# Latent attention: the product with the values in front of the transposes of the newer unit in TensorE's order

## The chip, the cores and the metric

One core of a Trainium2 chip runs the whole program. The metric is the device time of one execution in microseconds (us); before the change it is 2594.33 us, the median of three runs (2593.98 to 2594.98).

## The reference

Two sequences of 1024 tokens, each 1024 wide, go through two layers of an encoder trunk. A layer normalises its input, projects it with one matrix, and hands the columns to four head groups; the gated results are concatenated, projected, normalised and added to the input. The change lies in group B, latent attention (sizes: 4 heads, 64 plus 32 columns per head for the scores, 64 for the values, blocks of 128 queries):

```
q  = rmsnorm(q_lat) @ w_q_up;  kv = rmsnorm(kv_lat) @ w_kv_up     # rotary part of q and k rotated
for each block of 128 queries, each head:
    sc = (q_nope @ k_nope.T + q_rot @ k_rot.T) * (64 + 32) ** -0.5    # 128 x 1024
    p  = softmax(sc)                                                  # over 1024 keys
    o  = p @ v                                                        # 128 x 64
yb = o * silu(gate)
```

## The kernel before, in words

A pass is one layer of one sequence; the program makes four passes, each with the same instructions. In a pass TensorE projects the chunks of the input matrix (line 570), then come windowed attention (group D), latent attention (group B), and the output projection (line 842). Float32 operands are split into a rounded high part and a low part ("hi" and "lo"), so a product is made of two or three matmuls.

Latent attention works through 32 units (`NB`), one per head and block of 128 queries: unit u is head u // 8, block u % 8. Two following units make a pair w, and the product with the values is made for a pair at a time. The engines do this for a unit:

- TensorE, `b_scores(u)`: six matmuls into one of two pairs of PSUM banks (line 791), once the exponential of unit u-2 has been read out of it.
- VectorE, `b_max(u)`: the maximum of each row (1505), then its scaled negative, `bnb` (1507).
- ScalarE, `b_exp(u)`: the exponential into `Pb` with its row sum (1136), with `bnb` as bias. VectorE, `b_recip(u)`: the reciprocal of the sum (1520).
- TensorE, `b_transpose(u)`: eight transposes of `Pb` in two halves (806). The first half waits for the exponential; each half waits for VectorE's low part of the same half of unit u-1, which has read the same bank.
- ScalarE, `b_hi(u)`: two copies into `PTb`, high part (1145). VectorE, `b_lo(u)`: two subtractions, low part (1221).
- TensorE, `b_out(w, half)`: for half 0 two transposes that spread the reciprocals of both units (821), then eight matmuls of values by `PTb` (826); for half 1 eight more. Half 0 waits first for `bo_ok` of pair w-2 (its bank has been read), then for the reciprocals, and after line 821 for the low parts of both units. Half 1 has no wait.
- ScalarE, `b_half(w)`: two copies out of that bank (1156, 1157). VectorE, `b_combine(w)`: three operations (1528, 1530, 1533) that end in `cat`; the last one raises `bo_ok`.

Each engine runs a list of instructions in order, written out by hand as a loop over i. For iteration i the lists are:

```
TensorE: b_scores(i), b_transpose(i-1), b_out of half i-3
ScalarE: b_hi(i-1), b_exp(i), at odd i b_half((i-5)//2)
VectorE: b_max(i), b_recip(i-1), b_lo(i-1), at even i b_combine((i-6)//2)
```

So the first half of pair w comes at the odd iteration i = 2w + 3, where `b_transpose(i-1)` is that of the even unit 2w + 2. Some iterations carry more. At i = 10 and 18 (new head) ScalarE splits keys ahead of its `b_hi`, and VectorE has two more operations behind its `b_combine` (1501, 1221); at 11 and 19 each engine splits queries. At 3 and 5 VectorE has one more operation of this kind. At i = 20, 22, 24 and 26 ScalarE and VectorE each split an output weight at the end of the iteration. At i = 33 TensorE makes a first part of the output projection in front of `b_out`.

Of the kernel before, what the change touches and what calls it, by code (L numbers as in the profile page):

```python
# [86 lines left out]
NB = HEADS * NT  # L87
# [31 lines left out]
def build(nc, x, w_in, w_out, w_q, w_kv, w_pw, par, g_pre, g_post, rel_bias, onehot, band, rope, y):  # L119
    with ExitStack() as ctx:  # L120
# [311 lines left out]
        with nc.Fori(0, L) as layer:  # L432
          with nc.Fori(0, S) as seq:
            with nc.Block() as block:
# [112 lines left out]
                def _(pe):  # L547
# [228 lines left out]
                    def b_scores(u):  # L776
                        h, i = divmod(u, NT)
                        if i == 0:
                            pe.wait_ge(q["k_lo"], h + 1)
                            pe.wait_ge(q["q_lo"], h + 1)  # L780
                            pe.wait_ge(q["qrope_ok"], h + 1)
                            pe.wait_ge(q["ko_ok"], 1)
                            pe.wait_ge(q["zero_ok"], 2)
                        if u < 2:
                            pe.wait_ge(*free_at(("bqn0", "bk0")[u]))
                        if u >= 2:
                            pe.wait_ge(q["be_ok"], u - 1)
                        Q, Kk, rows = ((Qe, Ke, NOPE + ROPE), (Qo, Ko, P))[h % 2]
                        for a, b in three:
                            for half in range(2):  # L790
                                last = mm(ps[:, 2 * (u % 2) + half, :], Q[0:rows, a, i * P:(i + 1) * P],  # L791
                                          Kk[0:rows, b, half * HALF:(half + 1) * HALF],
                                          start=((a, b) == (0, 0)), stop=((a, b) == (1, 0)))
                        last.then_inc(q["bs_mm"], 1)

                    def b_transpose(u):

                        pe.wait_ge(q["be_ok"], u + 1)
                        for half in range(2):
                            if u >= 1:  # L800
                                pe.wait_ge(q["bpt_lo"], 2 * u + half - 1)
                            else:
                                pe.wait_ge(q["kf2_ok"], 1)
                            for k in range(NT // 2):
                                col = half * HALF + k * P
                                last = tr(ps[:, 4 + half, k * P:(k + 1) * P], Pb[:, u % 2, col:col + P], ident[:, :])  # L806
                            last.then_inc(q["bt_mm"], 1)

                    def b_out(w, half):


                        h = 2 * w // NT
                        bank = ps[:, 6 + w % 2, :]
                        if half == 0:
                            if w >= 2:
                                pe.wait_ge(q["bo_ok"], w - 1)
                            elif w == 0:
                                pe.wait_ge(q["qf2_ok"], 1)
                            pe.wait_ge(q["br_ok"], 2 * w + 2)
                            for i in range(2):  # L820
                                tr(bank[:, 256 + i * P:256 + (i + 1) * P],
                                   brc[:, 2 * w + i:2 * w + i + 1].broadcast_to([P, P]), ident[:, :])
                            pe.wait_ge(q["bpt_lo"], 4 * w + 4)
                        for k in range(half * NT // 2, (half + 1) * NT // 2):
                            for part in range(2):
                                last = mm(bank[:, 0:256], Vb[:, k, h, :, :], PTb[:, w % 2, part, k, :],  # L826
                                          start=(k == 0 and part == 0), stop=(k == NT - 1 and part == 1))
                        if half:
                            last.then_inc(q["bo_mm"], 1)

                    def out_product(n, blocks):

                        if blocks[0] == 0:
                            pe.wait_ge(q["clo2"], n + 1)
                            if n >= 2:
                                pe.wait_ge(q["o2_ok"], n - 1)
                        for k in blocks:
                            if n == 0:
                                pe.wait_ge(q["wlo"], POS[f"w_out{k}"] + 1 - PRE)
                            for a, b in three:  # L840
                                for h in range(2):
                                    last = mm(ps[:, 2 * (n % 2) + h, :], catR[:, n % 2, a, k, :],  # L842
                                              woR[k][:, b, h * HALF:(h + 1) * HALF],
                                              start=(k == 0 and (a, b) == (0, 0)),
                                              stop=(k == KD - 1 and (a, b) == (1, 0)))
                        if blocks[-1] == KD - 1:
                            last.then_inc(q["o_mm"], 1)

                    pe.wait_ge(q["vb_lo"], NT)
                    for i in range(NB + 3):  # L850
                        if i < NB:
                            b_scores(i)
                        if 1 <= i <= NB:
                            b_transpose(i - 1)
                        if i == NB + 1:
                            out_product(0, (0, 1))
                        if i >= 3:
                            b_out(*divmod(i - 3, 2))


                    out_product(0, range(2, KD))
# [47 lines left out]
                def _(act):  # L909
# [152 lines left out]
                    def d_exp(u):  # L1062
                        n, kv = DU[u]
                        _, nk, _ = keys(n)
                        act.wait_ge(q["dm_ok"], u + 1)
                        if u >= 2:
                            act.wait_ge(q["dt_mm"], u - 1)
                        for g in range(2):
                            c, m = 2 * u + g, dnm[:, 2 * (u % 2) + g:2 * (u % 2) + g + 1]
                            act.activation(dex[:, c:c + 1], parT[:, P_SINK + 2 * kv + g:P_SINK + 2 * kv + g + 1],  # L1070
                                           ACT.Exp, bias=m)
                            last = act.activation(Pd[:, u % 2, g, 0:nk * P], ps[:, 2 * (u % 2) + g, 0:nk * P], ACT.Exp,  # L1072
                                                  bias=m, scale=D_SCALE, accum_out=dsm[:, c:c + 1])
                        last.then_inc(q["de_ok"], 1)

                    def d_hi(u):
                        n, kv = DU[u]
                        _, nk, _ = keys(n)
                        act.wait_ge(q["dt_mm"], u + 1)
                        if u >= 4:  # L1080
                            act.wait_ge(q["do_mm"], (u - 3) // 2 + 1)
                        act.activation(PTd[:, u % 3, 0, 0:nk * 2 * P], bank45[:, 0:nk * 2 * P], ACT.Copy).then_inc(q["dpt_hi"], 1)
# [130 lines left out]
                def _(dve):  # L1213
# [202 lines left out]
                    def d_max(u):  # L1416
                        n, kv = DU[u]
                        _, nk, _ = keys(n)
                        s2 = 2 * (u % 2)
                        dve.wait_ge(q["ds_mm"], u + 1)  # L1420
                        if u >= 2:
                            dve.wait_ge(q["de_ok"], u - 1)
                        own.add(dve.tensor_reduce(dmx[:, s2:s2 + 2], ps[:, s2:s2 + 2, 0:nk * P], AX.X, ALU.max))
                        own.wait()

                        stt(dnm[:, s2:s2 + 2], dmx[:, s2:s2 + 2], -D_SCALE, ngs[:, 2 * kv:2 * kv + 2],
                            ALU.mult, ALU.min).then_inc(q["dm_ok"], 1)
# [265 lines left out]
```

## Time and profile before

| | |
|---|---|
| time, median of three runs | 2594.33 us |
| time of the profiled execution | 2596.92 us |
| its span (first to last instruction) | 2595.3 us |
| TensorE, VectorE, ScalarE busy over the span | 90%, 63%, 40% |
| the granted TensorE clock, mean over the span | 0.961 |

Times inside the span are counted from its start; one pass takes about a quarter of it. In the profile "PE" is TensorE's matmul, "PEld" its load of the stationary operand, which overlaps PE, "DVE" VectorE, "ACT" ScalarE. A matmul's end is modelled, so a busy PE is not the same as PE at its peak; the starts of the load group tell better when one group of matmuls follows another. In the timeline a row merges like instructions in a sequence; what stands in brackets at its end is how long the engine had been idle before it, and what released it.

### The profile page before, as it was taken

The numbers are of one execution on the slowest core, as the hardware profiler recorded it, in microseconds if no ns is written. First come the engines' busy times: TensorE is split into PE (matmuls) and PEld (weight loads), VectorE is DVE, ScalarE is ACT, GpSimd is POOL, SyncE is SP. The second block draws the span as 40 slices with busy tenths as digits, with TensorE's granted clock in tenths as the row PEclk, the third lists the DMA queues.
The fourth block names the chain that finished last, engine by engine and source line by source line (L and its number), as shares of the span: only waits on it lengthen the run. The fifth ranks groups of instructions, "written<-read, shape, count | busy, mean of one in ns | idle before, by whom it ended". The sixth has DMA issues, their size and how long they took to land. (4 is left out here: it accounts for less than half of the span.)

```text
span 2595.3 us, 29980 instructions
## 1 busy us (share of the span) xinstructions
PE 2329.6 (90%) x11714; PEld 1940.3 (75%) x11714; DVE 1638.4 (63%) x2195; ACT 1036.4 (40%) x1756; POOL 107.5 (4%) x148
## 2 busy tenths in 40 slices
PE   5999978889799997888979999788897999978888
PEld 4888866768688886677868887677786888777777
DVE  4259477974325948797422694779643279478964
ACT  3211275762321127575322113757522211375742
POOL 1000010001000001000100001000010000200001
PEclk8999999999899999899989999999998999999999
DMA  4111000024111100003311110000422111000041
GB/s 172 57 37 57 29 1 17 1 88 157 67 52 49 49 21 9 9 9 118 127 66 49 45 49 21 17 1 17 154 82 74 49 45 53 9 17 1 25 163 73
DMA packets 39593, 138.67 MB, mean 53 GB/s; under 512 B 4976, under 2 KB 5488, under 8 KB 39440
## 3 DMA queue, kind: packets, MB, share of 16 engines
q1 hardware_dynamic: 39440, 136.61, 15.0%
q8 instruction: 98, 1.61, 0.3%
q14 instruction: 55, 0.45, 0.1%
HBM read 118.77 MB, written 17.83 MB: 53 GB/s over the span
## 5 line engine op out<-in xcount | busy, mean ns | idle before, releaser
L570 PE MATMUL ps<-hT,stat 128*128 128x512 f32 x4416 | 1013.2, 391 | 0.0
L570 PEld LDWEIGHTS ps<-hT,stat 128*128 128x128 f32 x4416 | 829.7, 188 | 174.2 <-issue 1.9
L842 PE MATMUL ps<-woR,catR 128*128 128x512 f32 x1536 | 359.3, 395 | 22.0 <-DVE catR L1221 13.3
L842 PEld LDWEIGHTS ps<-woR,catR 128*128 128x128 f32 x1536 | 291.1, 191 | 86.5 <-DVE catR L1221 14.1
L1295 DVE SCALAR_TENSOR_TENSOR accC<-uC,parT,accC 128x1024 f32<-128x1024 f32 x240 | 290.3, 1278 | 0.0
L1221 DVE TENSOR_TENSOR stat<-raw,stat 128x1024 fp32r<-128x1024 f32 x92 | 112.3, 1221 | 134.6 <-ACT stat L943 134.3
L806 PE MATMUL ps<-ident,Pb 128*128 128x128 f32 x1024 | 137.3, 277 | 58.6 <-ACT Pb L1136 58.0
L1136 ACT ACTIVATE Pb<-ps,bnb,rsq 128x1024 f32<-128x1024 f32 x128 | 154.5, 1207 | 86.5 <-DVE bnb L1507 86.4
L806 PEld LDWEIGHTS ps<-ident,Pb 128*128 128x128 f32 x1024 | 113.1, 140 | 97.6 <-ACT Pb L1136 91.6
L943 ACT ACTIVATE stat<-raw 128x1024 fp32r<-128x1024 f32 x92 | 97.0, 1054 | 215.3 <-PE ps L570 215.0
L949 ACT ACTIVATE th<-ps 128x1024 f32<-128x1024 f32 x40 | 41.1, 1028 | 338.0 <-PE ps L570 338.0
L1221 DVE TENSOR_TENSOR PTb<-ps,PTb 128x512 fp32r<-128x512 f32 x256 | 163.2, 679 | 16.2 <-ACT PTb L1145 15.2
L1505 DVE TENSOR_REDUCE bmx<-ps 128x1 f32<-128x1024 f32 x128 | 156.1, 1219 | 16.1 <-PE ps L791 14.3
L1145 ACT ACTIVATE PTb<-ps 128x512 fp32r<-128x512 f32 x256 | 139.0, 595 | 46.9 <-PE ps L806 45.9
L826 PE MATMUL ps<-PTb,Vb 128*128 128x256 f32 x1024 | 154.8, 295 | 0.0
L826 PEld LDWEIGHTS ps<-PTb,Vb 128*128 128x128 f32 x1024 | 131.9, 193 | 0.0
L1204 ACT ACTIVATE junk<-ps 128x1024 f32<-128x1024 f32 x32 | 32.9, 1028 | 232.3 <-PE ps L842 232.3
L791 PE MATMUL ps<-Ke,Qe 96*128 96x512 f32 x384 | 110.4, 429 | 14.8 <-DVE Qo L1221 14.8
L1250 DVE SCALAR_TENSOR_TENSOR cat<-th,ps 128x1024 f32<-128x1024 f32 x24 | 29.3, 1222 | 142.7 <-ACT th L949 142.6
L1587 DVE TENSOR_SCALAR oss<-oss 128x1 f32<-128x1 f32 x32 | 4.9, 154 | 163.9 <-ACT junk L1204 163.9
L570 PE MATMUL ps<-hT,statE 128*128 128x512 f32 x384 | 97.6, 414 | 9.5 <-DVE hT L1221 9.5
L791 PEld LDWEIGHTS ps<-Ke,Qe 96*128 96x128 f32 x384 | 76.5, 211 | 30.7 <-issue 16.4
(193 smaller groups left out, 2823.6 us busy)
## 6 DMA issues: line engine op xcount, KB each, us to landing
raw<-w_in SPq DMA_DIRECT2D x103, 512.0 KB, 3.3
raw<-w_out SPq DMA_DIRECT2D x32, 512.0 KB, 3.3
y<-xs SPq DMA_DIRECT2D x32, 512.0 KB, 2.6
xs<-x SPq DMA_DIRECT2D x20, 512.0 KB, 4.1
xs<-y SPq DMA_DIRECT2D x20, 512.0 KB, 4.1
xd<-y SPq DMA_DIRECT2D x12, 512.0 KB, 10.0
xd<-x SPq DMA_DIRECT2D x8, 512.0 KB, 9.9
xp<-y SPq DMA_DIRECT2D x6, 512.0 KB, 3.7
```

The lines of the kernel that those rows point to most:

```text
L570: last = mm(ps[:, 2 * (c % 2) + h, :], w[:, a, k, :], hT[:, b, k, h * HALF:(h + 1) * HALF], start=(k == 0 and (a, b) == (0, 0)), stop=(k = ...
L791: last = mm(ps[:, 2 * (u % 2) + half, :], Q[0:rows, a, i * P:(i + 1) * P], Kk[0:rows, b, half * HALF:(half + 1) * HALF], start=((a, b) == ...
L806: last = tr(ps[:, 4 + half, k * P:(k + 1) * P], Pb[:, u % 2, col:col + P], ident[:, :])
L826: last = mm(bank[:, 0:256], Vb[:, k, h, :, :], PTb[:, w % 2, part, k, :], start=(k == 0 and part == 0), stop=(k == NT - 1 and part == 1))
L842: last = mm(ps[:, 2 * (n % 2) + h, :], catR[:, n % 2, a, k, :], woR[k][:, b, h * HALF:(h + 1) * HALF], start=(k == 0 and (a, b) == (0, 0)) ...
L943: act.activation(dst, src, ACT.Copy).then_inc(q["whi"], 1)
L949: return act.activation(th[:, :], src, ACT.Tanh, scale=0.5).then_inc(q["th_ok"], 1)
L1136: act.activation(Pb[:, u % 2, :], pair(u), ACT.Exp, bias=bnb[:, u:u + 1], scale=rsq[:, u % NT:u % NT + 1], accum_out=bsm[:, u:u + 1]).then ...
L1145: act.activation(PTb[:, w % 2, 0, half * NT // 2:(half + 1) * NT // 2, u % 2 * P:(u % 2 + 1) * P], ps[:, 4 + half, :].rearrange("p (k t) - ...
L1221: return tt(dst, a, hi.bitcast(F32), ALU.subtract)
L1295: conv.add(stt(accC[:, j, :], uC[:, j, int(t):int(t) + T], w, accC[:, j, :], ALU.mult, ALU.add))
L1505: own.add(dve.tensor_reduce(bmx[:, u:u + 1], pair(u), AX.X, ALU.max))
```

## The change

In the loop over i of TensorE's latent attention, `b_transpose(i-1)` moves from behind `b_scores(i)` to the end of the iteration, behind `b_out`. Nothing else is touched: no wait, no tile and no other engine's list.

```diff
                     for i in range(NB + 3):
                         if i < NB:
                             b_scores(i)
-                        if 1 <= i <= NB:
-                            b_transpose(i - 1)
                         if i == NB + 1:
                             out_product(0, (0, 1))
                         if i >= 3:
                             b_out(*divmod(i - 3, 2))
+                        if 1 <= i <= NB:
+                            b_transpose(i - 1)
```

## Rows read from the trace of the kernel before

**Rows 1.** Page, costliest groups: line, engine, tiles, count | busy us, mean ns | idle before, releaser.

```profile
L806 PE MATMUL ps<-ident,Pb 128*128 128x128 f32 x1024 | 137.3, 277 | 58.6 <-ACT Pb L1136 58.0
```

**Rows 2.** Stretches: us, busy us of PE, PEld, DVE, ACT, POOL; PEclk, DMA, GB/s.

```profile
461.00:558.00 97.00, 85.59 (x559) 73.00 (x559) 91.46 (x168) 73.63 (x130) 0.00 (x0) 0.98 0.09 29
502.00:516.00 14.00, 10.50 (x66) 8.88 (x65) 12.58 (x21) 10.23 (x19) 0.00 (x0) 0.93 0.00 1
528.00:552.00 24.00, 20.58 (x140) 17.84 (x139) 23.14 (x45) 18.51 (x33) 0.00 (x0) 1.00 0.25 89
```

**Rows 3.** Line 821 over the span: idle us and times before it, by releaser.

```profile
  DVE cat L1533: 4.3, 16
```

**Rows 4.** Timeline, regular pair, first pass: start us, us, engine, line, tiles, count [idle, releaser].

```profile
483.04 1.27 DVE L1221 TENSOR_TENSOR PTb<-ps,PTb 128x512 fp32r<-128x512 f32 x2
...
484.43 0.86 PEld L806 LDWEIGHTS ps<-ident,Pb 128*128 128x128 f32 x8 [0.76 <-ACT Pb L1136]
...
485.19 1.09 ACT L1145 ACTIVATE PTb<-ps 128x512 fp32r<-128x512 f32 x2 [0.81 <-PE ps L806]
485.46 1.21 DVE L1505 TENSOR_REDUCE bmx<-ps 128x1 f32<-128x1024 f32 x1
485.58 0.19 PEld L821 LDWEIGHTS ps<-ident,brc 128*128 128x128 f32 x2 [0.29 <-DVE cat L1533]
...
486.69 1.24 PEld L791 LDWEIGHTS ps<-Ko,Qo 128*128 128x128 f32 x6
```

**Rows 5.** Timeline, the regular pair after it.

```profile
489.86 1.27 DVE L1221 TENSOR_TENSOR PTb<-ps,PTb 128x512 fp32r<-128x512 f32 x2
...
491.38 0.99 PEld L806 LDWEIGHTS ps<-ident,Pb 128*128 128x128 f32 x8
...
492.27 1.09 ACT L1145 ACTIVATE PTb<-ps 128x512 fp32r<-128x512 f32 x2 [0.94 <-PE ps L806]
492.53 1.23 DVE L1505 TENSOR_REDUCE bmx<-ps 128x1 f32<-128x1024 f32 x1
...
494.04 1.20 ACT L1136 ACTIVATE Pb<-ps,bnb,rsq 128x1024 f32<-128x1024 f32 x1 [0.68 <-DVE bnb L1507]
...
496.15 1.09 ACT L1145 ACTIVATE PTb<-ps 128x512 fp32r<-128x512 f32 x2
```

**Rows 6.** Timeline, unit 1 and 2: high part, low part, next exponential.

```profile
443.89 1.08 ACT L1145 ACTIVATE PTb<-ps 128x512 fp32r<-128x512 f32 x2 [0.75 <-PE ps L806]
...
444.52 1.29 DVE L1221 TENSOR_TENSOR PTb<-ps,PTb 128x512 fp32r<-128x512 f32 x2 [0.27 <-ACT PTb L1145]
444.86 1.21 ACT L1136 ACTIVATE Pb<-ps,bnb,rsq 128x1024 f32<-128x1024 f32 x1
```

**Rows 7.** Timeline: the maximum of unit 5, that of unit 31, the last exponential.

```profile
453.12 1.23 DVE L1505 TENSOR_REDUCE bmx<-ps 128x1 f32<-128x1024 f32 x1 [0.28 <-PE ps L791]
...
557.32 1.23 DVE L1505 TENSOR_REDUCE bmx<-ps 128x1 f32<-128x1024 f32 x1
...
558.83 1.20 ACT L1136 ACTIVATE Pb<-ps,bnb,rsq 128x1024 f32<-128x1024 f32 x1 [0.81 <-DVE bnb L1507]
```

**Rows 8.** Timeline, the two later head changes: units 10 and 11, 17 to 22.

```profile
475.44 1.22 DVE L1501 CAST Qe<-qrR 32x2048 fp32r<-32x2048 f32 x1
...
477.83 1.21 DVE L1505 TENSOR_REDUCE bmx<-ps 128x1 f32<-128x1024 f32 x1
...
501.01 1.20 ACT L1136 ACTIVATE Pb<-ps,bnb,rsq 128x1024 f32<-128x1024 f32 x1 [0.56 <-DVE bnb L1507]
...
504.20 1.08 ACT L1145 ACTIVATE PTb<-ps 128x512 fp32r<-128x512 f32 x2
...
510.03 1.23 DVE L1505 TENSOR_REDUCE bmx<-ps 128x1 f32<-128x1024 f32 x1
...
515.13 2.25 PEld L791 LDWEIGHTS ps<-Ke,Qe 96*128 96x128 f32 x6
...
519.43 1.23 DVE L1505 TENSOR_REDUCE bmx<-ps 128x1 f32<-128x1024 f32 x1
```

## The prediction

> **What bounds the kernel now.** The whole-span shares mix stages, so I went from the page's costliest groups to the one stage that the change touches. The page's row for the transposes of line 806 shows 58.6 us of matmul idle time in front of them, put down to the exponential [rows 1]. That is what makes the change look good: half a product with the values would be done in that idle time. Next I read busy time by stretch. In the middle of latent attention of the first pass, 97.00 us long, VectorE is busy 91.46 us and the load side of TensorE 73.00 us [rows 2]. VectorE sets the pace there; at most 97.00 - 91.46 = 5.5 us per pass of its idle time can be won in this stretch, 22 us over four passes. Then I asked what line 821, the head of the product, waits for: 16 times for the last operation of `b_combine`, 4.3 us in all [rows 3]. So the product reaches its wait for `bo_ok` only just as that wait ends. Last I read the timeline of two regular pairs: at 485.58 line 821 starts 0.12 us after VectorE has gone on from `b_combine` to the next maximum (485.46) [rows 4]. The next pair's maximum is at 492.53 [rows 5]: a pair takes 7.07 us, nearly all of it VectorE's work.
>
> **The change, part by part.** No instruction is added or removed. At odd i the old order was scores(i), transposes of the even unit i-1, first half of the product; the new one is scores(i), product, transposes. At even i the product's second half has no wait of its own, and stands in front of transposes that wait for an exponential anyway, so that half costs nothing. At odd i the transposes now stand behind all waits of the product: the low parts of unit i-2 (which they needed themselves) and `bo_ok`, that is `b_combine`, which VectorE makes behind those low parts. This second wait is new to the transposes.
>
> Who queues behind them? ScalarE's list has the copies of unit i-1 in front of the exponential of unit i. So a late transpose of the even unit also holds the exponential of the odd one, though VectorE's maximum for it was ready long before. The transposes of the odd unit wait for that exponential, its copies for these, its low parts for the copies, and the next `b_combine` for its low parts. This closes a ring of one pair:
>
> `b_combine` done; line 821 and eight matmuls; transposes of the even unit; copies; exponential of the odd unit; its transposes; its copies; its low parts; `b_combine`.
>
> Its length, term by term:
> - From the end of `b_combine` (the start of the next maximum) to the start of what follows the product on TensorE: 486.69 - 485.46 = 1.23 us [rows 4].
> - From the start of the transposes to ScalarE's copy of their first half: 0.76 us where TensorE had been idle [rows 4], 492.27 - 491.38 = 0.89 behind other matmuls [rows 5]. They will stand behind the product, whose matmuls are shorter than the scores': 0.83, the middle.
> - Copies to the exponential behind them: 444.86 - 443.89 = 0.97 [rows 6].
> - Exponential of the odd unit to the copies of this unit: 496.15 - 494.04 = 2.11 [rows 5]; in it lie either `b_half` on ScalarE or the transposes on TensorE, which end together there.
> - Copies to low parts: 444.52 - 443.89 = 0.63 [rows 6].
> - Low parts and `b_combine` to the next maximum: 485.46 - 483.04 = 2.42 [rows 4] and 492.53 - 489.86 = 2.67 [rows 5]; 2.55.
>
> The sum is 8.32 us (8.12 to 8.50 by the ends), longer than the 7.07 us of VectorE's own work. A regular pair thus becomes ring-bound, about 1.25 us slower, and TensorE's idle time moves in front of line 821.
>
> Now the pass. From the maximum of unit 5 to that of unit 31 there are thirteen pairs, 557.32 - 453.12 = 104.20 us [rows 7]. The first products have no `bo_ok` to wait for, so the pairs before cost nothing. I name pairs by the odd unit at whose maximum they end.
> - Pair 7: the low parts of unit 6 start when the ring allows, 1.23 + 0.83 + 0.63 = 2.69 us behind the maximum of unit 5, in place of about 1.45 (a maximum of 1.23 us and two short operations). Behind that VectorE has the work of a pair with one split more, as the pair from 477.83 to 485.46, 7.63 us [rows 4, 8]. 7.63 + 2.69 - 1.45 = 8.87.
> - Pairs 9, 15, 17, 31, regular: 4 x 8.32 = 33.28.
> - Pairs 11 and 19, new head: exponential to copies is 504.20 - 501.01 = 3.19, with the key split between, and behind `b_combine` come two operations of 477.83 - 475.44 = 2.39 [rows 8]. 8.32 - 2.11 + 3.19 + 2.39 = 11.79, twice 23.58.
> - Pairs 13 and 21, the query split: the ring runs from the earlier `b_combine`, so 2.39 us of it are past at the maximum, and VectorE's own work stays the longer: as before, 7.63 and 519.43 - 510.03 = 9.40 [rows 4, 8].
> - Pairs 23, 25, 27: the weight split lies on VectorE behind `b_combine` and beside the ring: 3 x 8.32 = 24.96.
> - Pair 29: 8.32 less the one split (1.2) that lies in front of its first maximum: 7.12.
>
> Together 114.84, so +10.64. At the end the exponential of unit 31 starts 1.23 + 0.83 + 0.97 = 3.03 us behind its maximum instead of 558.83 - 557.32 = 1.51 [rows 7]: +1.52, and nothing after it has slack, since the output projection waits for these units. A pass loses 12.2 us, four passes 48.6. Against the profiled execution (2596.92) that is 2645.5; it took 2.6 us more than the median of the runs shown, so 2643 stands for the runs. With the ring's ends (0.2 either way in ten pairs and a little in the rest) a pass loses 10 to 14.2 us: 2634 to 2651.
>
> What hides the rest: the product's waits on low parts and reciprocals are over before `bo_ok`, since VectorE makes both ahead of `b_combine`. No DMA is issued or moved in the loop; the weight loads that follow it move with it.
>
> **The clock.** Where a head changes, 14.00 us hold 10.50 us of matmul and the granted clock is 0.93, with scores of 2.25 us instead of 1.24 at 515.13; in the stretch with the weight splits, 20.58 of 24.00 us, it stays 1.00 [rows 2, 4, 8]. The new order keeps TensorE's work and stretches the pair, so regular pairs come to stand near the second stretch and head changes beyond the first.
> The Trainium skill ("TensorE: Matmul & The Clock Gate", Part 1: The HAM clock gate) says that throttled is the default state and activity lifts it. By that rule a product held for two more microseconds per pair could bring the 1.2 GHz level into every pair; the drop at the second head change agrees, the weight splits at 1.00 speak against it for regular pairs. It is the second rival.
>
> **The rivals.**
> - *VectorE hides it.* If `b_combine` ended before TensorE comes to line 821 by more than the transposes' 0.86 us [rows 4], no new wait would arise and the pair would stay at 7.07: 2594, give or take 4. For it: VectorE's share. Against it: 16 waits at line 821 with the transposes still in front [rows 3], so without them the wait grows by nearly their length.
> - *The clock falls in the ring.* TensorE's part of the ring is 1.23 + 0.83 + 0.8 = 2.9 us; by 2.25 to 1.24 it grows by 0.81 of that, 2.3 us per pair that the low level covers. In three more pairs a pass: 4 x 3 x 2.3 = 28, so 2671; in the ten ring-bound ones, 2735.
> - *Faster: the product fills the wait for the exponential.* The place is TensorE in front of line 806, the price at most the 22 us of VectorE's idle time: 2572. It decides if ScalarE's copies are not late, that is if the new start of the transposes, 1.23 us after `b_combine`, leaves the copies ahead of VectorE's low parts. But copies follow after 0.83 and low parts after 0.63 more, 2.69 us after `b_combine`, where VectorE could begin after some 1.45. Only the last units' product could gain.
> - *The order has no effect,* because TensorE waits elsewhere: contained in the first.
>
> **How the numbers follow.** The ring at about full clock 0.70 (2634 to 2651, with a drop or two at the head changes up to 2660); the clock 0.15; hidden 0.08; faster 0.06; something slower that I don't see 0.01. Faster than before by over 0.2% (5 us, about what a measurement of this kernel tells from none): 0.06; within it 0.08; slower 0.86. For the range I go below the ring's low end, as pairs at heads and splits may be less ring-bound than I put them (without their share, 6 regular and near-regular pairs and the end: about 8 us a pass, less 1 for the ring's low end and less 1 for gaps that VectorE loses: 2618), and above it to the clock's first price: 2618 to 2675.
>
> **What would show it.** Right: line 821 has long idle time in front of it, released by line 1533, some 2 us in most pairs; idle time at line 806 shrinks for even units; ScalarE's copies of even units follow `b_combine` by 2.1 us; VectorE's low parts wait for the copies at each pair, about 1.2 us; maxima of odd units in regular pairs stand 8.3 us apart; head pairs 11.8. Wrong: if 821 does not wait, or maxima stay 7 us apart (hidden); if the scores in regular pairs take 2.25 us (clock). Projection stages should keep their time.

## The result and the profile after

The changed kernel takes 2655.0 us (median of four runs; 2654.63 to 2658.39) against 2594.61 us before (four runs, one more than above): 1.0236 times as long, 95% interval 1.0218 to 1.0254, so 60.4 us slower. Forecast were 2643 us and a loss of 48.6. The profiled execution took 2654.63 us, its span is 2653.0 us, its mean clock 0.964 (0.961 before).

The page's costliest groups, as in [rows 1]: line, engine, tiles, count | busy us, mean ns | idle before, releaser.

```profile
L1221 DVE TENSOR_TENSOR PTb<-ps,PTb 128x512 fp32r<-128x512 f32 x256 | 164.6, 683 | 77.6 <-ACT PTb L1145 77.1
...
L806 PE MATMUL ps<-ident,Pb 128*128 128x128 f32 x1024 | 140.0, 282 | 11.2 <-ACT Pb L1136 11.2
...
L821 PE MATMUL ps<-ident,brc 128*128 128x128 f32 x128 | 29.0, 311 | 96.4 <-DVE cat L1533 96.4
```

The idle time in front of the transposes, the change's aim, fell from 58.6 to 11.2 us. In its place 96.4 us stand in front of line 821, put down to the last operation of `b_combine`, and VectorE waits 77 us for the copies ahead of its low parts. Line 821 by itself, load and matmul side together, as in [rows 3]:

```profile
  DVE cat L1533: 215.0, 104
```

104 waits on two sides in four passes are 13 a pass: one at the end of each pair, from the pair that ends at unit 7 on. Busy time by stretch (us, then busy us of PE, PEld, DVE, ACT, POOL, then the granted clock): latent attention's middle, what follows the maximum of unit 7 for 3.4 us, a head change, the weight splits.

```profile
460.00:571.00 111.00, 88.58 (x555) 77.74 (x556) 91.83 (x167) 72.07 (x128) 0.00 (x0) 0.94 0.08 26
459.90:463.30 3.40, 3.34 (x19) 3.35 (x19) 1.42 (x4) 0.41 (x1) 0.00 (x0) 0.58 0.02 5
...
510.00:524.00 14.00, 11.09 (x65) 9.64 (x63) 12.20 (x21) 10.18 (x19) 0.00 (x0) 0.88 0.00 1
541.00:557.00 16.00, 13.06 (x90) 11.42 (x90) 14.70 (x28) 11.83 (x23) 0.00 (x0) 1.00 0.16 49
```

VectorE has as much to do as before (91.83 against 91.46 us [rows 2]) but now in 111 us, not 97. It has stopped being the bound. The timeline of one regular pair, maximum of unit 15 to that of unit 17, shows what the bound is:

```profile
497.46 1.23 DVE L1505 TENSOR_REDUCE bmx<-ps 128x1 f32<-128x1024 f32 x1
497.48 0.19 PEld L821 LDWEIGHTS ps<-ident,brc 128*128 128x128 f32 x2 [2.05 <-DVE cat L1533]
...
497.64 1.01 PEld L826 LDWEIGHTS ps<-PTb,Vb 128*128 128x128 f32 x8
...
498.60 0.90 PEld L806 LDWEIGHTS ps<-ident,Pb 128*128 128x128 f32 x8
...
499.40 1.09 ACT L1145 ACTIVATE PTb<-ps 128x512 fp32r<-128x512 f32 x2 [2.99 <-PE ps L806]
499.47 1.23 PEld L791 LDWEIGHTS ps<-Ke,Qe 96*128 96x128 f32 x6
...
500.37 1.21 ACT L1136 ACTIVATE Pb<-ps,bnb,rsq 128x1024 f32<-128x1024 f32 x1
500.73 1.14 PEld L826 LDWEIGHTS ps<-PTb,Vb 128*128 128x128 f32 x8
...
501.81 0.90 PEld L806 LDWEIGHTS ps<-ident,Pb 128*128 128x128 f32 x8
...
502.61 1.08 ACT L1145 ACTIVATE PTb<-ps 128x512 fp32r<-128x512 f32 x2
...
503.24 1.29 DVE L1221 TENSOR_TENSOR PTb<-ps,PTb 128x512 fp32r<-128x512 f32 x2 [0.47 <-ACT PTb L1145]
...
505.94 1.23 DVE L1505 TENSOR_REDUCE bmx<-ps 128x1 f32<-128x1024 f32 x1
```

Read it as the ring of the prediction: 1.14 (from the maximum to what follows the product), 0.80 (transposes to copies), 0.97 (to the exponential), 2.24 (to the odd unit's copies), 0.63, 2.70: 8.48 us, against 7.07 [rows 4, 5]. But see what TensorE does from 497.48 to 501.81: line 821, product, transposes, scores, second half, transposes, with no gap. In the kernel before, transposes that waited for an exponential started 1.34 us after its start (494.04 [rows 5] to 495.38):

```profile
495.38 0.86 PEld L806 LDWEIGHTS ps<-ident,Pb 128*128 128x128 f32 x8 [0.49 <-ACT Pb L1136]
```

The exponential at 500.37 would thus let the last ones start at 501.71; TensorE's list lets them start at 501.81. The middle of the ring has two sides of nearly equal length.

### The profile page after: what moved, and what is told of

It is laid out like the page before. It is cut to its first block and busy times, and to the rows that moved or that the text cites. A ratio compares the mean times of both kernels' runs of the same rounds, so it can differ in the third digit from the quotient of the medians.

```text
span 2653.0 us, 29980 instructions
## 1 busy us (share of the span) xinstructions
PE 2331.7 (88%) x11714; PEld 1949.3 (73%) x11714; DVE 1641.6 (62%) x2195; ACT 1032.5 (39%) x1756; POOL 107.6 (4%) x148
## 5 line engine op out<-in xcount | busy, mean ns | idle before, releaser
L943 ACT ACTIVATE stat<-raw 128x1024 fp32r<-128x1024 f32 x92 | 97.0, 1054 | 215.3 <-PE ps L570 215.0
L806 PE MATMUL ps<-ident,Pb 128*128 128x128 f32 x1024 | 140.0, 282 | 11.2 <-ACT Pb L1136 11.2
L826 PEld LDWEIGHTS ps<-PTb,Vb 128*128 128x128 f32 x1024 | 141.2, 200 | 9.5 <-DVE PTb L1221 4.8
L806 PEld LDWEIGHTS ps<-ident,Pb 128*128 128x128 f32 x1024 | 120.3, 145 | 16.4 <-ACT Pb L1136 16.4
L821 PE MATMUL ps<-ident,brc 128*128 128x128 f32 x128 | 29.0, 311 | 96.4 <-DVE cat L1533 96.4
```

The lines of the kernel that those rows point to most:

```text
L943: act.activation(dst, src, ACT.Copy).then_inc(q["whi"], 1)
```

## The experiments

All times are medians, each with its ratio to the kernel before on the same chip. "Pairs" are named by the odd unit at whose maximum they end; where a kernel has more lines, its later line numbers are higher, by two in the runs of the two halves and by ten in those with GpSimd.

**The move at even i alone**, as an edit of the changed kernel.

```diff
+                        if 1 <= i <= NB and i % 2 != 0:
+                            b_transpose(i - 1)
                         if i == NB + 1:
                             out_product(0, (0, 1))
                         if i >= 3:
                             b_out(*divmod(i - 3, 2))
-                        if 1 <= i <= NB:
+                        if 1 <= i <= NB and i % 2 == 0:
                             b_transpose(i - 1)
```

> The new order at even i alone (second half of the product in front of the odd unit's transposes); odd i as before. What stood on record, that the second half costs nothing: 2595 us, as before. Ring theory as the trace of after corrects it: once line 821 is released, TensorE's own list (821 and product 1.14, scores 1.23, second half 1.08), then transposes to copy 0.80, copy to low part 0.63, low parts and combine 2.70 make 7.58 us against VectorE's 7.07 in regular pairs, so four regular pairs and the end of each pass lose some 0.5 us each: 2602 to 2607 us. Rival, each half of the move costs the same: 2625 us.

2610.0 us, ratio 1.0067 (1.0050 to 1.0084). The second half is not free: it costs 15 us by itself. Line 821 waits for `b_combine` for 5.8 us in all, not 215.0. Regular pair in its timeline:

```profile
492.32 1.23 DVE L1507 TENSOR_REDUCE bmx<-ps 128x1 f32<-128x1024 f32 x1
492.35 0.19 PEld L821 LDWEIGHTS ps<-ident,brc 128*128 128x128 f32 x2 [0.17 <-DVE cat L1535]
...
493.45 1.24 PEld L791 LDWEIGHTS ps<-Ke,Qe 96*128 96x128 f32 x6
...
494.73 1.14 PEld L826 LDWEIGHTS ps<-PTb,Vb 128*128 128x128 f32 x8
...
495.82 0.90 PEld L806 LDWEIGHTS ps<-ident,Pb 128*128 128x128 f32 x8
...
499.94 1.23 DVE L1507 TENSOR_REDUCE bmx<-ps 128x1 f32<-128x1024 f32 x1
```

The odd unit's transposes start 3.47 us after line 821, behind product, scores and second half, and the pair takes 7.62 us, as the sum along TensorE's list said (7.58; the other regular pairs take 7.46 and 7.71). Two pairs that I had left out lose too, pair 7 (8.70, before 7.90) and pair 23 (8.97, before 8.01), so the loss is above the range expected. Pair 23 lost its time to the clock: over the 3.1 us from its start the granted clock is 0.60 to 0.66 in the four passes. With 1.0 us a pass, some 4 of the 15 us are the clock's.

**The move at odd i alone** (the two conditions exchanged).

> The new order at odd i alone (first half of the product, with its waits, in front of the even unit's transposes); even i as before. Ring theory: nearly all of the loss stays; the odd unit's transposes start with the end of the exponential instead of 0.09 us later behind the second half, so ten ring-bound pairs a pass gain 0.1 us: 2650 to 2655 us, regular pairs 8.4 us apart. Rival, each half costs the same: 2625 us.

2647.4 us, ratio 1.0210 (1.0193 to 1.0227). The odd half alone makes 52.6 of the 60.4 us, 3 us under the range expected. In the pairs the two halves don't add: pair 15 loses 0.64 us with the first, 1.39 with the second and 1.50 with both. (The times, 15.3 + 52.6 against 60.4, don't tell this from noise.) Pairs 15, 17 and 31 take 8.36 to 8.46 us, some 0.11 less than with both moves: by that much TensorE's side was the longer. Pair 9 takes 8.20, not 9.9: its slow clock (below) is gone. Pair 23 takes 9.07 to 9.35 in each pass, with a granted clock of 0.54 to 0.61 over its first 3.6 us.

**The bank released early.**

```diff
-                                pe.wait_ge(q["bo_ok"], w - 1)
+                                pe.wait_ge(q["bo_rd"], w - 1)
...
-                        own.add(tt(t, b[rows, 0:256], t, ALU.add))
-                        own.wait()
+                        tt(t, b[rows, 0:256], t, ALU.add).then_inc(q["bo_rd"], 1)
+                        dve.wait_ge(q["bo_rd"], w + 1)
```

> The changed order; VectorE releases the bank after the first of the three operations of b_combine, the only one that reads it, by a semaphore of its own, on which line 821 waits. Ring theory: the two other operations, 0.9 us, leave the ring; regular pairs go from 8.5 to about 7.6 us, head pairs from 11.5 and 11.9 by 0.9 down, pairs with a weight split to VectorE's 8.0; idle time at line 821 falls by about half: 2620 to 2630 us. Rival, the transposes are late because the product itself stands in front of them, whatever it waits for: 2655 us, no change.

2614.75 us, ratio 1.0078 (1.0062 to 1.0095): 40 of the 60 us are back with the changed order untouched. Regular pairs take 7.43 to 7.70, head pairs 10.61 and 11.02 (11.51 and 11.94 with the change alone), pairs with a weight split 8.00. The waits at line 821 hang on the first operation now:

```profile
  DVE tmpB L1528: 123.8, 104
```

The rival (late because of the product's own length, whatever it waits for) is out for these 40 us: the product stands where the change put it. Of the other 20 us the cause isn't shown: line 821 still waits, and regular pairs now take about what TensorE's list alone gave them in the run with even i (7.46 to 7.71); no run tells the two apart. The time came 5 us under the range expected; pair 9, at 7.43, lost its slow clock as well as the 0.9 us, and pair 23 takes 8.00 in each pass.

**The odd units' scores twice**, in the changed order.

```diff
-                        for a, b in three:
+                        for a, b in three * (2 if u % 2 else 1):
```

> The changed order; the six matmuls of the scores of each odd unit are issued twice (the second set starts the sums anew, so nothing else changes), 1.24 us more of TensorE per pair ahead of line 821. Ring theory: they run in the idle time in front of line 821 (1.9 to 2.9 us per pair) and the regular pairs stay at 8.5 us. If the idle time is what lets the clock fall at pair 9, pair 9 comes down from 9.9 to about 8.5 us: 2645 to 2656 us. Rival, TensorE's throughput is the bound: 1.24 us in fifteen pairs of four passes, 2725 us. Rival, the clock falls at pair 9 whatever TensorE does there: 2655 us with pair 9 still 9.9.

2654.3 us, ratio 1.0230 (1.0213 to 1.0247): TensorE has some 16 x 4 x 1.24 = 79 us more to do (an estimate from the 1.24 us of one set), and the kernel is no slower. Regular pairs stay at 8.5, pair 9 falls to 8.40 in each pass, and pair 23 to 8.30. Middle of latent attention, columns as above, then the wait at line 821 in the pair that ends at 469.93:

```profile
461.00:570.00 109.00, 101.18 (x643) 87.57 (x643) 93.38 (x171) 71.91 (x129) 0.00 (x0) 1.00 0.09 28
```

```profile
469.99 0.19 PEld L821 LDWEIGHTS ps<-ident,brc 128*128 128x128 f32 x2 [0.52 <-DVE cat L1533]
```

The granted clock is 1.00 where the change had 0.94. From the maximum of unit 5 to that of unit 31 the four passes gain 11.5 us in all. The whole time fell by so little because the first odd units find too little idle time to fill: from the maximum of unit 0 to that of unit 1 it takes 3.5 to 4.5 us, not 2.3, and pairs 3 and 5 take some 0.6 and 0.3 us more, about 10 us in all.

**`b_combine` in front of the low parts** on VectorE, in the changed order.

```diff
                             b_recip(i - 1)
-                            b_lo(i - 1)
                         if i >= 6 and i % 2 == 0:
                             b_combine((i - 6) // 2)
+                        if 1 <= i <= NB:
+                            b_lo(i - 1)
```

> The changed order; VectorE makes b_combine in front of the low parts of the same iteration instead of behind them, so bo_ok no longer follows the low parts. Ring theory: the waits at line 821 go, but the product then waits for the low parts, and the ring closes over b_half, b_combine and low parts: product 0.98, transposes to copies 0.80, copies to exponential 0.97, exponential to the end of b_half 2.1, b_combine 1.36, low parts 1.30, 7.5 us in a regular pair: 2605 to 2620 us. Rival, bo_ok alone makes the loss and nothing takes its place: 2595 us.

2638.1 us, ratio 1.0167 (1.0150 to 1.0184), above the expected range. The rival, that nothing takes the wait's place, is out: the matmuls of the product wait for the low parts 116 times, 102.1 us on both sides. Nor did the waits at line 821 go, as I had expected; 47.7 us of them are left:

```profile
  DVE cat L1533: 47.7, 53
```

I had the new ring too short as well: pairs 17 and 31 take 7.86, not 7.5, because `b_combine` starts 2.43 us after the exponential instead of 2.1, and some 5 to 6 us a pass go to the clock: pairs 9 and 15 take 9.1 and 9.4, pair 23 in three passes some 11 (8.34 in the fourth), each slow one with the even unit's transposes at 1.66 us instead of 0.90.

**The early release in the order of before.**

> The order before the change with the early release of the bank (line 821 waits for the first operation of b_combine alone). Ring theory: in the order of before this wait was only 4.3 us in the whole span and VectorE sets the pace, so nothing to be told from before: 2590 to 2595 us. Rival, the wait at line 821 already held the order of before back by the 0.9 us per pair that the early release gave in the changed order: 2565 us.

2594.6 us, ratio 0.9994 (0.9985 to 1.0004): no difference. No wait at line 821 is left in its trace. So the 4.3 us of waits there bound next to nothing before the change (pair 9 is 0.15 us shorter, pair 15 too in three of the passes), and the 0.9 us of the two operations count only once the ring is closed through them.

**The two operations on GpSimd, in either order.** `b_combine` keeps the early-release operation; the rest goes to GpSimd's list, and ScalarE's copy of the reciprocals takes over the factor 0.5:

```diff
+                    for w in range(NB // 2):
+                        ...
+                        pool.wait_ge(q["bo_rd"], w + 1)
+                        own.add(pool.tensor_tensor(t, t, rbB[rows, w % 2, :], ALU.mult))
+                        own.wait()
+                        pool.tensor_tensor(y_, t, y_, ALU.mult).then_inc(q["bo_ok"], 1)
```

> The order before the change with the early release, and the two last operations of b_combine on GpSimd (ScalarE's copy of the reciprocals takes the factor 0.5, which is exact). If VectorE's work sets the pace of the order of before: 0.9 us per pair leave it, regular pairs go from 7.0 to about 6.5 us, where TensorE's own 6.4 us stop the gain, head pairs lose 0.9: 2560 to 2580 us. Rival, GpSimd's operations (0.8 us each by the 2.3 us of its 128x768 subtraction) come late for b_half or slow VectorE: 2594 us or more.

> The changed order with the same early release and the two operations on GpSimd. Ring theory: the ring of the run with the early release stays (regular pairs 7.5 to 7.6 us), since the two operations were out of it already; only pairs that VectorE bounds gain: 2600 to 2612 us, 30 us above the order of before with the same edit. Rival, with VectorE relieved the order no longer matters: within 6 us of it.

In the order of before 2573.5 us, ratio 0.9918 (0.9901 to 0.9934), so faster than both kernels; in the changed order 2612.4 us, ratio 1.0063 (1.0047 to 1.0080), 38.9 us slower than the same edit in the old order, where 30 were expected. Regular pairs take 6.65 to 6.79 and 7.42 to 7.69 us. Pair 23 takes 9.73 in each pass of the changed order, with transposes of 1.66 us in the first pass, and 8.46 in the old one. VectorE's work was the bound of the old order, and taking it away shows there at once; in the new order the regular pairs stay where the early release had put them (7.42 to 7.70).

## Why the prediction was right, and what it mis-sized

The direction, the wait and its place came as forecast: `bo_ok` at line 821, thirteen waits a pass of about 2 us, the idle time mostly gone from line 806, maxima of regular pairs 8.5 us apart (forecast 8.3). That this wait makes 40 of the 60 us is shown, not argued: releasing it 0.9 us earlier takes 0.9 us out of each regular and head pair; putting work into it costs those pairs nothing; without the move at odd i it is down to 5.8 us. For the other 20 us the wait and TensorE's own list are not told apart. The time lies in the range of the text (2618 to 2675) and above the forecast's own (2634 to 2651). Per pass the maxima of unit 5 and unit 31 are 119.84, 118.35, 116.98 and 117.07 us apart, on average 118.06, where the sum had 114.84. (With the 1.34 us at the end of the pass, below, and 104.18 before, that is 15.22 us a pass, 60.9 in four; the medians differ by 60.4.) In its steps:

- *The regular pair.* 8.32 in the sum, 8.48 to 8.58 in pairs 15, 17 and 31, at and above the upper end of its own bounds (8.50): low parts and `b_combine` took 2.70, above both rows read, and the stretch from exponential to copies 2.24 in place of 2.11. That is 0.7 of the 3.2 us per pass.
- *"That half costs nothing"* was the step that failed. The second half is in the ring: TensorE's list from line 821 to the odd unit's transposes is 4.33 us, a little longer than the side over ScalarE that I summed. That this cost the sum only 0.11 us a pair is luck: the other side happens to be nearly as long; alone the move at even i costs 15 us. "ScalarE's copies hold the exponential" is thus one of two sides, and by these rows mending that side alone would gain next to nothing in this order; no run tests it.
- *The clock* was under-sized, and is the rest. Pair 9 took 9.92 to 9.95 in each of the four passes, 1.6 us over the sum; pair 23 took 11.10 and 9.60 in the first two passes, 8.30 in the others (sum 8.32). I had placed drops at head changes alone. Pair 9 in the first pass:

```profile
459.95 0.19 PEld L821 LDWEIGHTS ps<-ident,brc 128*128 128x128 f32 x2 [2.70 <-DVE cat L1533]
...
460.12 1.52 PEld L826 LDWEIGHTS ps<-PTb,Vb 128*128 128x128 f32 x8
...
461.59 1.66 PEld L806 LDWEIGHTS ps<-ident,Pb 128*128 128x128 f32 x8
```

After a wait of 2.70 us the product takes 1.52 us and the transposes 1.66, not 1.01 and 0.90; the granted clock is 0.58 over these 3.4 us, that is mostly the lower of its two levels (1.2 and 2.4 GHz). After waits of 2.05 us it stays at the upper one (497.48 above), but the length of one wait doesn't decide alone: after 2.86 us at the start of pair 15 the product took 1.01 us:

```profile
489.01 0.19 PEld L821 LDWEIGHTS ps<-ident,brc 128*128 128x128 f32 x2 [2.86 <-DVE cat L1533]
...
489.18 1.01 PEld L826 LDWEIGHTS ps<-PTb,Vb 128*128 128x128 f32 x8
```

The clock rival had the mechanism, at 2.3 us per pair; measured are 1.6 at pair 9, 1.3 and 2.8 at pair 23, in fewer places than it needed to win. With more work in the gap pair 9 is back at 8.40, so for this pair it is shown that the clock fell by the idle time. The Trainium skill ("TensorE: Matmul & The Clock Gate", Part 1: The HAM clock gate) has activity as what lifts the throttle, and that run agrees: 101.18 us of matmul in 109 give 1.00, 88.58 in 111 give 0.94.

- *The rest came as worked out:* pair 7 8.97 (8.87), head pairs 11.51 and 11.94 (11.79), pairs 13 and 21 7.63 and 9.40 to 9.45 (before 7.63 and 9.40), split pairs 8.30 to 8.34 beside the two with a slow clock (8.32), pair 29 7.02 (7.12). The end of the pass lost 1.34 us (1.52): from the last maximum to the resumed output projection 590.33 - 570.69 = 19.64, before 575.62 - 557.32 = 18.30. Two small terms put at nothing were not: pair 5, before the sum begins, lost 0.27 us a pass (7.67, before 7.40), and DMAs are issued in the loop, four loads of output weights from 519.56 on, which start at 527.45 after the change. The wait for these weights ahead of the resumed projection is 1.17 us in both traces.

What stays open: why pair 23 fell to the lower clock in two passes and not in the other two, where the same instructions stood the same distances apart to within some 0.1 us, and why it fell in every pass of the runs of the two halves. Open too is how the 20 us that the early release leaves divide between the wait and TensorE's list.

## What to carry to other kernels

An idle engine is not yet time to be won: the idle time in front of the transposes belonged to an engine that was not the bound. Before work is moved into such a gap, list every wait of the moved group, and follow each releaser to what it waits for in turn; a wait that held nothing up at the end of an iteration can close a ring across four engines at its start. In a ring sum both sides wherever it splits, the engine's own list as well as the chain through the others, and count the idle time that the ring makes as a risk for TensorE's clock.

## What the runs showed of the hardware that was not expected

With the two operations on GpSimd, some of GpSimd's operations and some of VectorE's with two operands in SBUF take longer where they run at the same time. In the old order:

```profile
470.57 1.22 DVE L1511 CAST Qe<-qrR 32x2048 fp32r<-32x2048 f32 x1
470.62 1.76 POOL L907 TENSOR_TENSOR tmpB<-tmpB,rbB 64x256 f32<-64x256 f32 x1 [5.31 <-DVE tmpB L1538]
471.82 1.64 DVE L1231 TENSOR_TENSOR Ke<-kF,Ke 64x1024 fp32r<-64x1024 f32 x1
472.46 1.60 POOL L909 TENSOR_TENSOR cat<-tmpB,cat 64x256 f32<-64x256 f32 x1
```

Beside VectorE's maximum at 487.90, which reads PSUM, GpSimd's first operation takes 0.73 us (487.94), and its second 0.74 (488.75). Here the first takes 1.76 us, most of it beside a copy with one operand that keeps its 1.22 us. The second takes 1.60 us, and the key split that runs beside both takes 1.64 us, where it took 1.22 before. In the same kernel pairs 23, 25 and 27 took 8.46, above their 8.00 of before; there VectorE's weight splits, also on two SBUF operands, took 1.68 to 1.69 us (1.22 to 1.23 before) and waited 1.01 us for ScalarE besides. This took back part of what the relief gave elsewhere, some 1.4 us a pass.
